# Side loads issued by GpSimd, and the first input tiles made ahead of the first weight unit

## The edit

ScalarE keeps one side load, `norm_mix`; GpSimd issues the others. Those for the gMLP stage and the convolution go out right after the identity matrix is ready, the mLSTM and router loads after `w_spatial` has been masked. The gain rows of the other norms go to a tile of their own and are transposed two units later. ScalarE and VectorE make half of the input tiles, then split the first unit, then make the other half; VectorE splits the second unit before it computes the norm's statistics.

```diff
@@ gpsimd, after ident
+            def rows(dst, r0, src, arrived):
+                n_rows = src.shape[0] * src.shape[1] // P
+                pool.dma_start(dst[r0:r0 + n_rows, :], src.rearrange("j (k p) -> (j k) p", p=P)).then_inc(arrived, 16)
+
+            pool.dma_start(w_s[:], A["ga_w_s"][0].rearrange("g t s -> t g s")).then_inc(spatial_in, 16)
+            for j, name in enumerate(("norm_ffn", "norm_ple")):
+                rows(rows_c, 2 * KD * j, A[name], gain_rows_in)
+            rows(rows_a, 0, A["mb_conv_w"][0], rows_in)
+            for j, name in enumerate(("mb_conv_b", "mb_norm_g", "mb_skip")):
+                rows(rows_a, KI * (CONV + j), A[name], rows_in)
+            pool.dma_start(b_s[:], A["ga_b_s"][0].rearrange("g t -> (g t)").partition_broadcast(P)
+                           .rearrange("p (g t) -> p g t", g=G)).then_inc(spatial_in, 16)
+            pool.dma_start(ln_g[:], A["ga_ln_g"][0].partition_broadcast(P)).then_inc(ln_in, 16)
+            pool.dma_start(ln_b[:], A["ga_ln_b"][0].partition_broadcast(P)).then_inc(ln_in, 16)
...
             g.memset(w_s[0:64, :, 64:P], 0.0).then_inc(consts_ready, 1)
+
+            for j, name in enumerate(("mb_wq", "mb_wk", "mb_wv")):
+                pool.dma_start(qkv_w[:, j, :, :], A[name][0].rearrange("(c n) i d -> (n i) c d", n=32)).then_inc(mlstm_in, 16)
+            pool.dma_start(w_gate[:], A["mb_w_gate"][0].rearrange("(k p) n -> p k n", p=P)).then_inc(mlstm_in, 16)
+            pool.dma_start(b_gate[:], A["mb_b_gate"]).then_inc(mlstm_in, 16)
+            pool.dma_start(router[:], A["fe_router"][0].rearrange("(k p) e -> p k e", p=P)).then_inc(router_in, 16)
@@ scalar
-            for j, name in enumerate(("norm_mix", "norm_ffn", "norm_ple")):
-                rows(rows_b, 2 * KD * j, A[name], gain_rows_in)
+            rows(rows_b, 0, A["norm_mix"], mix_rows_in)
             normalise(XR_GMLP)
+            act.wait_ge(prep_turned, 1)
+            a.copy(vec_b[:, 0:2 * KD], ps[1][:, 0:2 * KD]).then_inc(gains_copied, 1)
+            act.wait_ge(gains_copied, 1)
+            turn_hi_pair(XR_GMLP, 0, 0)
+            turn_hi_pair(XR_GMLP, 0, 1)
             split_hi(1)
-            act.wait_ge(prep_turned, 1)
-            a.copy(vec_b[:], ps[1][:, 0:6 * KD]).then_inc(gains_copied, 1)
-            act.wait_ge(gains_copied, 1)
-            turn_hi(XR_GMLP, 0)
-            rows(rows_a, 0, A["mb_conv_w"][0], rows_in)
...
+            turn_hi_pair(XR_GMLP, 0, 2)
+            turn_hi_pair(XR_GMLP, 0, 3)
...
             split_hi(U_GIN + 3)
-            act.dma_start(ln_g[:], A["ga_ln_g"][0].partition_broadcast(P)).then_inc(ln_in, 16)
-            act.dma_start(ln_b[:], A["ga_ln_b"][0].partition_broadcast(P)).then_inc(ln_in, 16)
-            for j, name in enumerate(("mb_wq", "mb_wk", "mb_wv")):
-                act.dma_start(qkv_w[:, j, :, :], A[name][0].rearrange("(c n) i d -> (n i) c d", n=32)).then_inc(mlstm_in, 16)
-            act.dma_start(w_gate[:], A["mb_w_gate"][0].rearrange("(k p) n -> p k n", p=P)).then_inc(mlstm_in, 16)
-            act.dma_start(b_gate[:], A["mb_b_gate"]).then_inc(mlstm_in, 16)
-            act.dma_start(router[:], A["fe_router"][0].rearrange("(k p) e -> p k e", p=P)).then_inc(gain_in, 16)
@@ vector
+            dve.wait_ge(ident_ready, 1)
+            dve.wait_ge(gains_copied, 1)
+            turn_lo_pair(0, 0, 0)
+            turn_lo_pair(0, 0, 1)
+            split_lo(1)
+            turn_lo_pair(0, 0, 2)
+            turn_lo_pair(0, 0, 3)
+            split_lo(2)
             normalise(XR_GMLP)
-            split_lo(1)
-            dve.wait_ge(gains_copied, 1)
-            turn_lo(XR_GMLP, 0, 0)
             split_lo(U_GIN + 3)
@@ tensor
             pe.wait_ge(ident_ready, 1)
+            pe.wait_ge(mix_rows_in, 16)
+            m.transpose(ps[1][:, 0:2 * KD], rows_b[0:2 * KD, :], ident[0:2 * KD, 0:2 * KD]).then_inc(prep_turned, 1)
             turn(XR_GMLP)
```

More of the change, by code:

```diff
@@ L208, in build @@
         rows_b = at("rows_b", O_PH, [P, P])
+        rows_c = at("rows_c", O_PH + 512, [P, P])
         v = at("v_tok", O_PH + 16 * KB, [P, NT, GD])
@@ L290, in build @@
         sums = sem("sums")
+        mix_rows_in = sem("mix_rows_in")
         gain_rows_in = sem("gain_rows_in")
@@ L298, in build @@
         gain_in = sem("gain_in")
+        router_in = sem("router_in")
         final_in = sem("final_in")
@@ L549, in _ @@
                                 ALU.mult).then_inc(skip_ready, 1)
-            pool.wait_ge(gain_in, 32)
+            pool.wait_ge(gain_in, 16)
             for t in range(NT):
@@ L585, in normalise, with turn_hi_pair @@
                 a.activation(xn[:, 0, :], x[:, 0, :], ACT.Square, accum_out=ss[:, 0:1]).then_inc(squares, 1)
+            def turn_hi_pair(r, g0, kp):
+                act.wait_ge(turned, (KD // 2) * r + kp + 1)
+                for k in (0, 1):
+                    ins = a.activation(hTh[:, 2 * kp + k, :], ps[4 + kp][:, T * k:T * (k + 1)], ACT.Copy,
+                                       scale=vec_b[:, g0 + 2 * kp + k:g0 + 2 * kp + k + 1])
+                ins.then_inc(hi_turned, 1)
             def turn_hi(r, g0):
                 for kp in range(KD // 2):
[L590 to L594, removed]
+                    turn_hi_pair(r, g0, kp)
             def rows(dst, r0, src, arrived):
@@ L599, in rows @@
                 act.dma_start(dst[r0:r0 + n, :], src.rearrange("j (k p) -> (j k) p", p=P)).then_inc(arrived, 16)
-            for j, name in enumerate(("norm_mix", "norm_ffn", "norm_ple")):
-                rows(rows_b, 2 * KD * j, A[name], gain_rows_in)
+            rows(rows_b, 0, A["norm_mix"], mix_rows_in)
             normalise(XR_GMLP)
-            split_hi(1)
-            act.wait_ge(prep_turned, 1)
-            a.copy(vec_b[:], ps[1][:, 0:6 * KD]).then_inc(gains_copied, 1)
-            act.wait_ge(gains_copied, 1)
-            turn_hi(XR_GMLP, 0)
-            rows(rows_a, 0, A["mb_conv_w"][0], rows_in)
[L610 to L614, removed]
+            act.wait_ge(prep_turned, 1)
[3 more added lines that the diff above has]
+            turn_hi_pair(XR_GMLP, 0, 1)
+            split_hi(1)
+            turn_hi_pair(XR_GMLP, 0, 2)
+            turn_hi_pair(XR_GMLP, 0, 3)
             def gate_hi(g):
@@ L945, in normalise @@
                     elif r in (XR_GMLP, XR_MLSTM):
-                        if r == XR_GMLP and not t:
-                            dve.wait_ge(ident_ready, 1)
                         d.tensor_scalar(diag[:, t, :], ident[:], rstd[:, t:t + 1], None, ALU.mult).then_inc(diag_ready, 1)
@@ L967, in turn_router_side, with turn_lo_pair @@
                     ins.then_inc(hT32_odd, 1)
+            def turn_lo_pair(g0, nth, kp):
+                dve.wait_ge(hi_turned, (KD // 2) * nth + kp + 1)
+                for k in (0, 1):
+                    kk = 2 * kp + k
+                    ins = d.scalar_tensor_tensor(out=hTl[:, kk, :], in0=ps[4 + kp][:, T * k:T * (k + 1)],
+                                                 scalar=vec_b[:, g0 + kk:g0 + kk + 1], in1=hTh[:, kk, :].bitcast(F32),
+                                                 op0=ALU.mult, op1=ALU.subtract)
+                ins.then_inc(h_ready, 1)
             def turn_lo(r, g0, nth):
                 for kp in range(KD // 2):
[L971 to L977, removed]
+                    turn_lo_pair(g0, nth, kp)
             def embedding_lo(l):
@@ L1009, in _ @@
                 if i == 2:
-                    dve.wait_ge(prep_turned, 4)
+                    dve.wait_ge(prep_turned, 5)
+                    d.tensor_copy(vec_b[:, 2 * KD:], ps[4][:, 256:256 + 4 * KD]).then_inc(prep_copied, 1)
                     d.tensor_copy(vec_a[:], ps[4][:, 0:(CONV + 3) * KI]).then_inc(prep_copied, 1)
@@ L1532, in _ @@
             pe.wait_ge(ident_ready, 1)
+            pe.wait_ge(mix_rows_in, 16)
+            m.transpose(ps[1][:, 0:2 * KD], rows_b[0:2 * KD, :], ident[0:2 * KD, 0:2 * KD]).then_inc(prep_turned, 1)
             turn(XR_GMLP)
-            pe.wait_ge(gain_rows_in, 16 * 3)
-            m.transpose(ps[1][:, 0:6 * KD], rows_b[0:6 * KD, :], ident[0:6 * KD, 0:6 * KD]).then_inc(prep_turned, 1)
             pe.wait_ge(gains_copied, 1)
@@ L1543, in _ @@
                 if i == 1:
+                    pe.wait_ge(gain_rows_in, 16 * 2)
+                    m.transpose(ps[4][:, 256:256 + 4 * KD], rows_c[0:4 * KD, :], ident[0:4 * KD, 0:4 * KD]).then_inc(prep_turned, 1)
                     pe.wait_ge(rows_in, 16 * 4)
@@ L1571, in _ @@
                 if i == 3:
-                    pe.wait_ge(prep_copied, 3)
+                    pe.wait_ge(prep_copied, 4)
                     for g in range(4):
@@ L1797, in experts @@
                 turn(XR_MOE)
+                pe.wait_ge(router_in, 16)
                 for k in range(KD):
```

## What the kernel has to compute

```python
def rms_norm(x, g):
    xf = x.astype(jnp.float32)
    y = xf * lax.rsqrt(jnp.mean(xf * xf, axis=-1, keepdims=True) + EPS)
    return (y * g.astype(jnp.float32)).astype(x.dtype)

def gmlp_mixer(h, w_in, ln_g, ln_b, w_s, b_s, w_out):
    B, S, _ = h.shape
    nb = S // GMLP_BLOCK
    uv = jax.nn.gelu(h @ w_in, approximate=False)
    u, v = jnp.split(uv, 2, axis=-1)
    v = layer_norm(v, ln_g, ln_b)
    v = v.reshape(B, nb, GMLP_BLOCK, GMLP_GROUPS, GMLP_GROUP_DIM)
    w = jnp.where(chunk_causal_mask(GMLP_BLOCK)[None], w_s, 0.0).astype(v.dtype)
    mixed = jnp.einsum('gts,bnsgc->bntgc', w, v) + b_s.T.astype(v.dtype)[None, None, :, :, None]
    return (u * mixed.reshape(B, S, GMLP_DIM)) @ w_out

x = x + gmlp_mixer(rms_norm(x, norm_mix[0]), ...)
```

## Where the time went without the edit

| what | value |
|---|---|
| median of 3 runs | 1532.64 us (1530.01 to 1533.65) |
| span of the profiled execution | 1534.1 us |
| PE busy | 1446.5 us (94%) |
| DVE busy | 1163.3 us (76%) |
| ACT busy | 892.0 us (58%) |
| POOL busy | 81.0 us (5%) |
| bytes moved by DMA | 380.49 MB, mean 248 GB/s |

### One profiled run, no edit

How to read it: one execution, slowest core, us unless ns; L and a number is a source line. 1 busy time by engine, 2 the same in 40 slices (tenths; PEclk the granted TensorE clock), 3 DMA queues, 4 the chain that set the end, 5 groups by cost and what they waited for, 6 DMA issues and landing times.

```text
span 1534.1 us, 21310 instructions
## 1 busy us (share of the span) xinstructions
PE 1446.5 (94%) x7318; PEld 1225.1 (80%) x7318; DVE 1163.3 (76%) x1511; ACT 892.0 (58%) x1149; POOL 81.0 (5%) x88
## 2 busy tenths in 40 slices
PE   5689999999899999979999999999999999999996
PEld 4579878888799988868878888888788887887875
DVE  3486664555676557879899899898998998989976
ACT  2434344434452343447777677777776777777763
POOL 0050000000023150010000000000000000000000
PEclk9799999999998999979999999999999999999998
DMA  9553545555532321569999999999999999999931
GB/s 356 126 165 132 168 159 188 184 192 188 170 110 65 101 83 56 160 218 336 350 346 352 339 336 371 323 352 338 351 353 330 348 367 325 349 341 344 367 143 42
DMA packets 279100, 380.49 MB, mean 248 GB/s; under 512 B 25058, under 2 KB 229506, under 8 KB 278786
## 3 DMA queue, kind: packets, MB, share of 16 engines
q1 hardware_dynamic: 262784, 373.34, 71.9%
q10 hardware_dynamic: 16258, 6.37, 1.6%
HBM read 378.62 MB, written 1.05 MB: 247 GB/s over the span
## 4 chain that ended last, share of the span: by engine, by line
PE 86%; DVE 8%; issue 3%; ACT 2%; ACTq 1%; DMA 0%; DVEq 0%; SPq 0%
PE bank L1438 25%; PE bank L1440 25%; PE bank L1439 25%; PE bank L1857 2%; DVE weights_lo L910 2%; DVE weights_lo L1375 2%; PE bank L1682 1%; PE bank L1903 1%; PE bank L1667 1%; PE bank L1757 1%; ACTq L625 1%; ACT weights_hi L844 1%; DVE hT_lo L974 1%; PE bank L1669 0%; PE bank L1562 0%
## 5 line engine op out<-in xcount | busy, mean ns | idle before, releaser
L1375 DVE TENSOR_TENSOR weights_lo<-raw_weights,weights_hi 128x1024 fp32r<-128x1024 f32 x526 | 615.7, 1220 | 61.8 <-ACT weights_hi L844 57.4
L844 ACT CAST weights_hi<-raw_weights 128x1024 fp32r<-128x1024 f32 x526 | 525.5, 1054 | 121.4 <-PE bank L1440 120.8
L910 DVE TENSOR_TENSOR weights_lo<-raw_weights,weights_hi 128x1024 fp32r<-128x1024 f32 x184 | 232.7, 1312 | 59.9 <-ACT weights_hi L576 59.0
L1438 PE MATMUL bank<-weights_hi,gathered_hi 128*128 128x512 f32 x704 | 275.1, 391 | 0.2
L1440 PE MATMUL bank<-weights_lo,gathered_hi 128*128 128x512 f32 x704 | 275.1, 391 | 0.0
L1439 PE MATMUL bank<-weights_hi,gathered_lo 128*128 128x512 f32 x704 | 274.2, 390 | 0.0
L576 ACT CAST weights_hi<-raw_weights 128x1024 fp32r<-128x1024 f32 x184 | 182.9, 1053 | 93.5 <-PE bank L1440 59.5
L1438 PE MATMUL bank<-weights_hi,hiddenT_hi 128*128 128x512 f32 x440 | 180.5, 410 | 0.0
L1440 PE MATMUL bank<-weights_lo,hiddenT_hi 128*128 128x512 f32 x440 | 172.9, 393 | 0.0
L1439 PE MATMUL bank<-weights_hi,hiddenT_lo 128*128 128x512 f32 x440 | 171.3, 389 | 0.0
L1438 PEld LDWEIGHTS bank<-weights_hi,gathered_hi 128*128 128x128 f32 x704 | 132.2, 188 | 28.1 <-DVE weights_lo L1375 0.6
(11 more groups left out here) (260 smaller groups left out, 1768.8 us busy)
## 6 DMA issues: line engine op xcount, KB each, us to landing
raw_weights<-in_fe_w_gate SPq DMA_DIRECT2D x176, 512.0 KB, 4.6
raw_weights<-in_fe_w_up SPq DMA_DIRECT2D x176, 512.0 KB, 5.6
raw_weights<-in_fe_w_down SPq DMA_DIRECT2D x176, 512.0 KB, 4.9
raw_weights<-in_ga_w_in SPq DMA_DIRECT2D x32, 512.0 KB, 8.3
raw_weights<-in_mb_w_in SPq DMA_DIRECT2D x32, 512.0 KB, 4.4
raw_weights<-in_fd_w_gate SPq DMA_DIRECT2D x22, 512.0 KB, 4.0
raw_weights<-in_fd_w_up SPq DMA_DIRECT2D x22, 512.0 KB, 5.0
raw_weights<-in_fd_w_down SPq DMA_DIRECT2D x22, 512.0 KB, 4.2
```

The costliest lines, as they stand in the source:

```text
L844: a.copy(whi[:, (U_MOE + j) % HIS, half], raw[:, s, half]).then_inc(hi_ready, 1)
L910: d.tensor_tensor(wlo[:, slot_of(u), half], raw[:, slot_of(u), half], whi[:, u % HIS, half].bitcast(F32), ALU.subtract).then_inc(lo_ready, 1)
L1375: d.tensor_tensor(wlo[:, s, half], raw[:, s, half], whi[:, (U_MOE + j) % HIS, half].bitcast(F32), ALU.subtract).then_inc(lo_ready, 1)
L1438: m.matmul(o, sh, mh, start=start, stop=False, **kw)
```

## On the chip

The edit saved 0.89% of the run time.

The change makes the kernel faster: 1518.37 us (median of five, 1517.46 to 1527.53) against 1533.65 us before, ratio 0.9911, 95% interval 0.9884 to 0.9938. The ratio is taken over all the executions; the two medians alone lie 15.3 us apart (0.9900). At 1532.64 us, the median on which the prediction stood, the ratio is worth 13.6 us (1532.64 x 0.0089), against the 21.5 us that the sum had.

The account below looks back on a forecast made before the run. Until about 50 us the kernel was bound by keeping TensorE fed, which ScalarE's load issues interrupted. Standstill 19.6 us plus about 2 us slow matmuls, opening effects cancelling: 1532.6 - 21.5 = 1511 us, range 1505 to 1519 us.

Parts of the forecast that it names:

- the sum: Whole kernel: 19.6 us TensorE standstill plus about 2 us slow matmuls, estimated as 21.5 us saved; opening counted as zero.
- the stall goes whole: Before about 50 us: taking load issues off ScalarE removes TensorE's single 19.6 us standstill entirely.
- the restart: Just after TensorE's standstill: nine or ten slow matmuls at 0.2 us extra disappear, saving about 2 us.
- I count these as a draw: At the start: 1 to 2 us saved by input tiles first cancels a first weight unit landing 1 to 3 us later.
- The new order: At the start: making input tiles first and moving statistics back could save about 1 to 2 us of TensorE's 4.4 us wait.
- The slow side: Small loads hold GpSimd some 80 us, TensorE waits for mixing weights, about 1540 us; chance of slower 0.03.

## Review

### Why the gain came, and why a third of it did not

**Main cause, shown.** The six small loads (three block-diagonal mLSTM weights, two gate loads, the router) held ScalarE's sequencer until 48.8 us, the next cast of a weight unit waited for it, and TensorE stood for 19.6 us. With nothing but these six moved to GpSimd the kernel took 1510.8 us (ratio 0.9850, 0.9821 to 0.9879) and TensorE reached the transposes of the spatial weights at 37.65 us rather than 58.50 us. The change moves them as well, but issues them earlier, and 13.6 us of gain are left. These are the issues on ScalarE before the change (start, us, engine, line, operation); the second of the three weight loads, 19.45 us from 16.62 us on, stands between the first two lines:

```profile
15.68 0.91 ACTq L625 DMA_DIRECT2D qkv_w<-in_mb_wq  x1
...
36.09 7.43 ACTq L625 DMA_DIRECT2D qkv_w<-in_mb_wv  x1
43.55 1.00 ACTq L626 DMA_DIRECT2D w_gate<-in_mb_w_gate  x1
44.58 3.77 ACTq L627 DMA_DIRECT2D b_gate<-in_mb_b_gate  x1
48.38 0.38 ACTq L628 DMA_DIRECT2D router<-in_fe_router  x1
```

**Right: the stall goes whole.** The prediction took the 19.6 us from the wait of TensorE, not the 30.8 us that ScalarE sat idle, because TensorE had work in hand for part of that. It held: the wait is gone from the trace of after.

**Right, though only in the kernel with the six moved alone: 21.5 us for stall and restart.** The prediction added 19.6 us for the stall and about 2 us for slow matmuls behind it. The kernel with the six moved alone gained 20.9 us at the spatial transposes and 21.8 us at the first embedding matmul (363.1 against 384.9 us).

**Wrong: the restart was counted as gone.** The prediction took about 2 us of slow matmuls behind the gap as saved. That was a little large to begin with: before the change eight steps behind the gap took 3.52 us (51.21 to 54.73 us) rather than 1.84 us at 0.23 us each, 1.7 us extra. After the change TensorE stops for 1.95 and 2.81 us, and from 33.32 to 36.67 us its matmuls step by 0.43 us again rather than 0.23 us: the granted clock was 0.63 from 32 to 36 us, part of it at 1.2 GHz and the rest at 2.4 GHz. Eight such steps, at up to 0.2 us extra, make 1.5 us, nearly all that was to be saved. The view by stretches of after, for TensorE alone, shows the clock (stretch, its length, busy time and count, granted clock, DMA share, GB/s):

```profile
32.00:36.00 4.00, 3.47 (x9) 0.63 1.05 386
```

**Wrong, the step that failed: "I count these as a draw".** The prediction set 1 to 2 us saved by making the input tiles first against a first unit 1 to 3 us late, and let the matter end with that unit. It counted the transfers of the 3 MB of large side loads, but of the six small ones only the issue and not the transfer, which now also comes early. The first unit was late by 2.4 us (cast at 11.12 us, not 8.75), within what was said; but the second and the third were later still against the kernel with only the six moved (21.58 and 30.17 us, not 13.98 and 15.88), and the sum had nothing for them. So the term that was put at nothing cost 7.9 us at the spatial transposes (45.59 against 37.65 us) and 8.1 us at the first embedding matmul (371.2 against 363.1 us); 21.5 less 7.9 us is the 13.6 us measured. The 7.9 us are 0.6 us from the later start (13.52 against 12.95 us), 4.8 us in the two stops, 1.5 us in the slow steps named above, and some 1.0 us that was not traced piece by piece.

What makes the units late was shown by moving loads in time. With the small loads held back until six units were used, the DMA engines moved 387 GB/s from 21.5 to 30 us, not 183 GB/s, at the same share of 1.05; the third cast came at 22.60 us, not 30.17, and the transposes 5.8 us earlier. With the large side loads held back too, the second cast came at 11.97 us and the transposes another 3.6 us earlier, at 36.15 us. So, with the loads taken away in this order, the larger part of the cost was that of six loads of 0.5 MB in all, the smaller that of 3 MB. Why the small ones move so few bytes in the time was not tested.

Before the change the six ran at a low rate as well (83 GB/s at a share of 1.05 from 44 to 48 us), and no weight unit came late by that: SyncE's next weight load was itself waiting, for up to 26.0 us, until TensorE freed a slot of the ring. TensorE's stop was then due to ScalarE being held and not to late weights. The Trainium skill, page "DMA: Bandwidth & Descriptors", section "SWDGE vs HWDGE vs iDMA", says that each DMA engine takes turns between its queues; a load on GpSimd's queue therefore takes turns from the weights on SyncE's. The trace agrees: the second and third units were cast at 21.58 and 30.17 us with the side loads beside them and at 11.97 and 14.22 us without, and the third unit's load stood in SyncE's queue from 4.66 us on, 9.5 us before the first small load was issued.

**The new order was worth nothing here.** With the old order of input tiles and statistics, and the loads on GpSimd, TensorE began 1.6 us later (15.13 against 13.52 us) and reached the transposes at 45.43 us, the same as after: the late third unit swallows it. What the order was to save is there: from the first cast to the first weight matmul after takes 2.40 us, and with the old order 4.36 us: the 2 us between them are the upper end of what the prediction gave the new order. With all side loads held back (also 2.40 us) TensorE reached the transposes at 36.15 us, 1.5 us ahead of the kernel with the old order and only the six moved; these two differ in the large loads as well. That the order pays where the weights are early is therefore likely, but not shown.

**The slow side did not come.** The prediction's strongest rival was that the small loads would hold GpSimd for some 80 us, as they had held ScalarE, and make TensorE wait for the mixing weights, at about 1540 us. They took GpSimd about 7.2 us in all, from 14.16 to 21.29 us, and its next work came at 77.77 us.

The measured 1518.37 us, or 1519.0 us by the ratio (1532.64 x 0.9911), is at the upper edge of the range that was given, 1505 to 1519 us; the direction was right and the size was 13.6 us where 21.5 us were forecast. The five executions also spread by 10 us (mean granted clock 0.98 in the longest, 0.985 in the shortest), which no term of the sum had.

### What to carry to other kernels

When the issue of a load holds an engine, moving the issue frees the engine and leaves the transfer: ask when the transfer will now run, and whether the loads it runs beside are early or just in time. Here the same six loads cost TensorE nothing when issued from 27 us on, and about 5.8 us when issued from 14 us on, so a load that is not needed for hundreds of microseconds is better issued once the weight ring is full. Count a small load by the time that it takes the DMA engines, not by its bytes.

### What the runs showed of the hardware that was not expected

- The same load with the same shape (32 KB, `mb_wk`) occupied ScalarE's sequencer for 19.45 us and GpSimd for 1.17 us. The first of the three block-diagonal loads, of the same shape, had taken ScalarE 0.91 us, and the third 7.43 us, so it is not the making of one load that takes long; what it waited for, room in its queue or something else, stays open. The Trainium skill, page "Perfetto Trace Analysis", section "What "DMA-bound" means", reads a solid stretch of DMA slices on the issuing engine as descriptor generation; 0.91 and 19.45 us for equal loads fit that only in part.
- A busy share of 1.05 of the DMA engines meant 387 GB/s with weights alone and 183 GB/s with the six small loads among them. Share and rate have to be read together.
